# Loading an output weight by plain transfers and casting it on ScalarE, in a hybrid decoder layer

**Trace summary.** One profiled execution on the slowest core, in us unless ns is written; L12 is line 12 of the kernel. 1 busy time (PEld: TensorE's weight loads), 2 busy tenths in 40 slices (PEclk: granted clock), 3 DMA queues, 4 the chain that ended last, 5 costly groups with the idle time before them and its releaser, 6 DMA issues.

```text
span 397.3 us, 7314 instructions; the slowest of 8 cores (389.0 to 397.3 us)
## 1 busy us (share of the span) xinstructions
PE 334.9 (84%) x2418; PEld 168.3 (42%) x2418; DVE 241.5 (61%) x466; ACT 163.7 (41%) x350; POOL 72.7 (18%) x135
## 2 busy tenths in 40 slices
PE   0389397877999968995999999887999999979991
PEld 0234154434575434442554444333554444444540
DVE  0823633488997622368799731487698731578965
ACT  3543133694131332496152333870262214871322
POOL 5701560102300420101200331001101301001011
PEclk9999798998999987999899999995999999999997
DMA  7996999999996392992310179973000549400014
GB/s 194 269 269 199 287 265 242 193 243 242 241 181 126 102 318 48 235 277 34 81 52 0 69 203 158 243 227 54 0 2 1 209 119 235 180 2 0 2 53 159
DMA packets 26484, 59.75 MB, mean 150 GB/s; under 512 B 3280, under 2 KB 12128, under 8 KB 26432
## 3 DMA queue, kind: packets, MB, share of 16 engines
q1 hardware_dynamic: 17856, 39.26, 34.4%
q0 software_dynamic: 7728, 19.34, 23.5%
q10 hardware_dynamic: 864, 0.69, 0.6%
HBM read 57.38 MB, written 12.34 MB: 175 GB/s over the span
## 4 chain that ended last, share of the span: by engine, by line
PE 58%; DVE 15%; DMA 12%; issue 7%; SPq 3%; ACT 2%; DVEq 1%; ACTq 1%; POOL 0%; POOLq 0%
PE pb L410 30%; PE pb L498 13%; DMA stg<-w_in 6%; PE pb L422 3%; DMA ud<-ubuf 3%; PE pb L524 2%; PE pb L442 2%; DVE p L1008 2%; DMA u<-uds 2%; DMA u<-ud 2%; SPq L382 2%; PE pb L398 1%; DVE hT L968 1%; PE pb L510 1%; DVE cb L1034 1%
## 5 line engine op out<-in xcount | busy, mean ns | idle before, releaser
L410 PE MATMUL pb<-hT,win 128*128 128x512 bf16 x800 | 191.0, 395 | 8.9 <-DVE cvh L1036 6.5
L410 PEld LDWEIGHTS pb<-hT,win 128*128 128x128 bf16 x800 | 78.6, 101 | 106.9 <-issue 27.8
L498 PE MATMUL pb<-wout,u 128*128 128x512 bf16 x256 | 57.1, 379 | 0.8 <-DVE u L1080 0.5
L804 ACT ACTIVATE yq<-stg 128x1024 bf16<-128x1024 f32 x17 | 18.0, 1059 | 56.2 <-DVE stg L1103 56.2
L498 PEld LDWEIGHTS pb<-wout,u 128*128 128x128 bf16 x256 | 24.7, 98 | 30.9 <-issue 3.0
L999 DVE TENSOR_REDUCE nmx<-pb 128x2 f32<-128x512 f32 x32 | 20.6, 686 | 21.5 <-PE pb L433 21.4
L1103 DVE TENSOR_TENSOR stg<-stg,pb 128x512 f32<-128x512 f32 x34 | 22.8, 685 | 13.5 <-PE pb L498 13.1
L771 ACT ACTIVATE p<-pb,nmx 128x256 bf16<-128x256 f32 x64 | 29.9, 503 | 2.6 <-DVE nmx L999 2.5
L398 PE MATMUL pb<-idb,xh 128*128 128x128 bf16 x136 | 12.1, 241 | 22.2 <-DVE xh L948 22.2
L1094 DVE SCALAR_TENSOR_TENSOR stg<-stg,rs,gfin 128x1024 f32<-128x1024 f32 (+1 forms) x18 | 21.9, 1223 | 10.4 <-POOL rs L1323 10.3
L1320 POOL TENSOR_SCALAR rs<-ss 128x1 f32<-128x1 f32 x17 | 5.0, 291 | 122.9 <-ACT yq L804 122.9
(11 more groups left out here) (146 smaller groups left out, 421.3 us busy)
## 6 DMA issues: line engine op xcount, KB each, us to landing
stg<-xp SPq DMA_DIRECT2D x16, 512.0 KB, 13.2
xpr<-xp SPq DMA_DIRECT2D x14, 512.0 KB, 9.7
stg<-w_in SPq DMA_DIRECT2D x13, 512.0 KB, 12.6
yp<-stg POOLq DMA_DIRECT2D x12, 512.0 KB, 3.2
u<-ud SPq DMA_DIRECT2D x27, 135.0 KB, 4.7
win<-w_in POOLq DMA_DIRECT2D x3, 1024.0 KB, 35.1
stg<-w_mem SPq DMA_DIRECT2D x4, 512.0 KB, 13.8
wout<-w_out POOLq DMA_DIRECT2D x1, 2048.0 KB, 43.0
```

Source lines behind the costliest of these rows:

```text
L410: i = pe.matmul(p[:], lhsT=win[:, c, k, :], rhs=hT[b % 2][:, k, :], start=(k == 0), stop=(k == 7))
L498: i = pe.matmul(banks[t, half][:], lhsT=o[:, k, t * 128:(t + 1) * 128], rhs=wout[:, k, half * 512:(half + 1) * 512], start=(k == 0), stop= ...
L804: act.activation(out=yq[2], in_=x_res((b, t))[0], func=AF.Square, accum_out=ss2[:, n % 4:n % 4 + 1]).then_inc(c_sq2, 1)
```

**Timings so far.**

- median of 3 runs: 401.91 us (401.82 to 402.31)
- the profiled execution: 398.91 us, span of its slowest core 397.3 us
- TensorE (PE) busy: 334.9 us, 84% of the span
- ScalarE (ACT) busy: 163.7 us, 41%
- VectorE (DVE) busy: 241.5 us, 61%
- share of the DMA engines, 60 to 120 us: 1.05, 1.06, 1.05, 1.05, 1.05, 1.09 for each 10 us
- TensorE busy, 80 to 130 us: 7.66, 8.57, 10.00, 10.00, 10.00 us of each 10 us
- ScalarE busy, 80 to 120 us: 9.22, 4.02, 1.23, 3.67 us of each 10 us
- `w_out` transfer of GpSimd: issued at 76.7 us, landed 43.0 us later
- weighted sum over V of block 0 (L453): TensorE starts it at 100.46 us
- first output projection (L498): TensorE starts it at 121.2 us; on another core it waited 1.6 us for `w_out`

**Computes.**

```
h    = rmsnorm(x, g_norm)
proj = h @ w_in                          # columns: bg cg v za | ab gb zb | q zx
out_a = bg * dwconv3(cg * v) * silu(za)
u     = ab * sigmoid(gb)
out_b = silu(layernorm(dwconv31(u))) * silu(zb)
out_x = softmax(q k^T / 8) v * silu(zx)  # 4 heads, 256 memory tokens
y     = rmsnorm(x + concat(out_a, out_b, out_x) @ w_out, g_final)
```

**Patch.**

`w_out` is loaded by SyncE in eight plain f32 transfers of 512 KB, through slots 0 to 3 of `stg`, each slot twice. ScalarE casts each to bf16: two after the softmax step of tile 1 of block 0, two after that of tile 2, four after the second gate of group A. The first four loads are issued ahead of the last two loads of x tiles for block 1, the others behind them, each once its slot has been cast. The residual tiles of block 0 now wait for the last four casts, and the output projection waits for all eight. The transfer of GpSimd is gone.

```diff
+WO_SLOT = [i % 4 for i in range(8)]
+        def wo_loaded(i):
+            s = WO_SLOT[i]
+            return d_w[s], 16 * (WSLOT.count(s) + i // 4 + 1)
...
-                    on.wait_ge(d_wout, 16)
+                    on.wait_ge(c_wo, 8)
...
+            def cast_wo(i):
+                on.wait_ge(*wo_loaded(i))
+                act.activation(out=wout[:, i, :], in_=stg[:, WO_SLOT[i], :], func=AF.Copy).then_inc(c_wo, 1)
...
                 for t in range(3):
                     exps(b, t)
                     conv_out(b, t)
                     if t == 1:
                         copy_cg(b, 0)
+                    if b == 0 and t:
+                        cast_wo(2 * t - 2)
+                        cast_wo(2 * t - 1)
                 exps(b, 3)
                 if nxt:
                     square_x(*nxt[2])
                 gate_a(b, 0)
                 copy_cg(b, 1)
                 if nxt:
                     square_x(*nxt[3])
                 gate_a(b, 1)
+                if b == 0:
+                    for i in range(4, 8):
+                        cast_wo(i)
                 if g0 is not None:
                     exps_s(g0 + 1)
                 copy_cg(b, 2)
...
-                if b == 0:
-                    pool.dma_start(out=wout[:], in_=w_out[:, :, :], max_dma_last_dim=4096).then_inc(d_wout, 16)
...
+            def load_wo(i):
+                if i < 4:
+                    for n in range(17):
+                        if WSLOT[n] == i:
+                            on.wait_ge(*w_cast(n))
+                else:
+                    on.wait_ge(c_wo, i - 3)
+                sp.dma_start(out=stg[:, WO_SLOT[i], :], in_=w_out[:, i, :]).then_inc(d_w[WO_SLOT[i]], 16)
...
             def load_res(b, t):
                 if n < 4:
-                    on.wait_ge(*w_cast(12 + n))
+                    on.wait_ge(c_wo, 5 + n)
...
             sp.dma_start(out=gfin[:], in_=g_final.partition_broadcast(128)).then_inc(d_gfin, 16)
             for b in range(4):
...
+                if b == 0:
+                    for i in range(4):
+                        load_wo(i)
                 for k in NEXT[b][2:]:
                     load_x(*k)
+                if b == 0:
+                    for i in range(4, 8):
+                        load_wo(i)
                 for t in range(4):
                     load_res(b, t)
```

More of the change, by code:

```diff
@@ L228, in build_nc @@
         c_first = sem("act_first")
+        c_wo = sem("wout_cast")
         g_set, g_self, g_w4 = sem("pool_set"), sem("pool_self"), sem("conv_taps")
-        d_idf, d_gfin, d_cst, d_sca, d_scb, d_wout, d_zero = (sem("dma_" + n) for n in ("ident", "gfin", "cst", "sca", "scb", "wout", "zero"))
+        d_idf, d_gfin, d_cst, d_sca, d_scb, d_zero = (sem("dma_" + n) for n in ("ident", "gfin", "cst", "sca", "scb", "zero"))
         d_x = [sem("dma_x%d" % i) for i in range(4)]
```

**Effect.** Slower: a run takes 3.2% more time than it did.

The changed kernel took 414.61 us (413.64 to 416.61), the kernel before in the same comparison 401.87 us (401.19 to 402.31). The ratio is 1.0325, 95% interval 1.0284 to 1.0366: slower, by 12.7 us in the medians.

The account below looks back on a forecast made before the run. TensorE's static list was taken to hang on ScalarE and VectorE through block 0's softmax, without gaps from 100 us on. Casts waiting for loads lose about 10 us, gaps return about 1 us: 411 us, range 405 to 417.

Parts of the forecast that it names:

- The last leg of the forecast path: Block 0, from the fourth cast (about 102 us) through x tile, square, gate and VectorE to TensorE's weighted sum near 111 us.
- the removed transfer was nearly off the path: GpSimd's transfer landed at 119.7 us for a projection started at 121.2 us; one core waited 1.6 us for it.
- the loads would land at about 89, 93, 97 and 101 us: SyncE's queue in block 0's softmax: first four loads, behind g_final at 85.3 us, land 3.9 us apart per 512 KB.
- a cast takes about 1.06 us: ScalarE: each of the 8 added casts takes about as long as the square over the same tile, 1.06 us.
- the weighted sum would start at 111 us, held by the gate: TensorE, block 0: gate near 107.5 us delays VectorE by 12 us; weighted sum starts near 111 instead of 100.46 us.
- gaps would give back about 1 us: Whole kernel: of the loss of about 10 us, gaps give back about 1 us.
- The way to the other side: SyncE's queue faster without GpSimd's transfer: loads land before 83 us, casts cost some 1 us, 1.6 us wait saved: 401.3 us; faster 0.06.

**Why the prediction was right, and where its terms were off.**

The prediction was 411 us in a range of 405 to 417 us, slower with a chance of 0.88; the time was 414.61 us against 401.87 us. The direction and the cause held. The last leg of the forecast path, from the fourth cast to TensorE's weighted sum, was another one than forecast, and longer.

**The main cause** is where the first four loads and casts stand in two in-order lists, and not the work of casting. On core 5 ScalarE's casts wait 11.9 us among the softmax steps of block 0 for loads that the busy queue brings late; the exponentials of tile 3 come 18.6 us later than before, and TensorE's weighted sum 16.5 us. The x tile that the next gate needs is queued behind the same loads. With the x tiles ahead of the loads and the casts behind the gates, the loss was 0.68% (409.08 us against 406.12 us for the kernel before on that chip), where the change had cost 3.25% on another chip. Moving only the casts left 2.59% (416.84 us), some 3 us of it a new wait of the last four casts; moving only the x tiles ahead left 3.44% (420.14 us). So either place alone is enough, but each by its own wait: casts among the softmax steps hold tile 3, and with the casts out of the way VectorE waits 9.2 to 15.3 us for the gate, whose x tile stands behind the loads. Eight casts that wait for no load cost 0.12% (-0.06% to 0.29%).

**That the removed transfer was nearly off the path** was right: GpSimd's transfer had landed at 119.7 us for a projection at 121.2 us, and on the four cores that waited for it before the wait was 0.3 to 2.2 us. The projection came 13.2 us later in the median of the cores.

**That the loads would land at about 89, 93, 97 and 101 us** was right in the median of the cores, where the first cast started at 89.2 us and the fourth at 100.5 us. On core 5, from which the forecast was made, they started at 94.20 and 104.16 us. The term that failed there was the start: `g_final`, with the four loads queued behind it, was taken to land at 85.3 us as before, and landed at 90.4 us. From one execution to the other its landing moved by -3.0 to 5.5 us on the eight cores and by 1.0 us in their median, so there is some luck in how closely the forecast fits the median. The pace on core 5 was right or a little too slow: the first cast followed 3.8 us behind `g_final`, and the next three came 3.3 us apart on average, where 3.9 us had been put. The Trainium skill, page "DMA: Bandwidth & Descriptors", section "Queues, rings and completion order", says that each DMA engine takes turns between the queues that have work, packet by packet; by that, SyncE's loads share the engines with GpSimd's weight transfers. The trace agrees as far as it goes: from 70 to 100 us on this core after the change, packets of GpSimd's queue took 58.5% of the engines' time and those of SyncE's queue 41.2%, so both were served in that stretch; the order of single packets it does not show.

**That a cast takes about 1.06 us** was right: 1.05 us in the median of eight. The Trainium skill, page "ScalarE: Activation LUTs", section "What ACT_TABLE_LOAD costs", gives 186 ns plus 0.833 ns per element for an activation with immediate scale and bias, which makes an estimate of 1.04 us for 1024 elements.

**That the weighted sum would start at 111 us, held by the gate**, was too early, and the path was wrong. The forecast went from the fourth cast through the x tile, its square and the gate to VectorE. But when the gate ended, at 110.65 us on core 5, VectorE was still at the work behind tile 3; it took the gate at 111.35 us without a wait, and so on every core. What held the weighted sum ran from the fourth cast over the exponentials of tile 3 and VectorE's work on them to TensorE: TensorE waited 3.84 us for a copy that VectorE made at 109.08 us, and then had the layer norm sums, eight matmuls that took 3.57 us, two groups of transposes and eight more that took 1.89 us to run. From the end of the fourth cast to the weighted sum this took 11.7 us (105.2 to 116.9 us) on core 5 and 10.9 to 12.3 us on the eight cores, where the forecast had left 9 us (102 to 111 us). On core 5 the later fourth load adds about 3 us to that. In the medians, where the loads came as forecast, the weighted sum started at 112.8 us (99.0 us before), so there the leg is the whole of the miss. Of the leg, a small part is TensorE's clock. From the layer norm sums to the weighted sum TensorE took 7.3 us on core 5 (109.6 to 116.9 us), and 6.7 us before the change (93.8 to 100.5 us). Its granted clock there was 0.66 to 0.76 from 80 to 120 us, where before it had been 0.83 to 1.00; between its two levels, 1.2 and 2.4 GHz, it sat at the lower one for much of a stretch in which it waited 6.75 and 3.84 us. The Trainium skill, page "TensorE: Matmul & The Clock Gate", section "What's actually happening", says that the throttled state is the default and that activity releases it; the two durations of eight matmuls of one form agree, 3.57 us soon after the wait of 3.84 us and 1.89 us some 5 us later.

**That gaps would give back about 1 us** failed on core 5, where the weighted sum was 16.5 us late and so was the projection. In the median of the cores 0.6 us came back (13.8 us late, then 13.2 us), on the cores that no longer waited for GpSimd's transfer.

**The way to the other side**, loads that land before 83 us because GpSimd's transfer is gone, did not come about: the first cast began at 85.46 us on the earliest core and at 94.20 us on the latest, after waits of 3.9 to 9.3 us. Before the change GpSimd's transfer had stood behind three others in its own queue, issued at 54.3 to 55.8 us on core 5, the slowest of which took 47.4 us to land, until 102 to 103 us; the DMA engines' busy share from 70 to 100 us was 1.04 to 1.07 both before and after. So taking it out relieved nothing that shows before that. It relieved the time after: the DMA engines were busy for 0.04 of the stretch from 110 to 120 us, in which no engine waited for a load.

**What to carry to other kernels.**

Before a load is moved from one queue to another, look at what stands in the new queue at that moment and at what will now stand behind it: here 2 MB were put ahead of a tile that a gate was waiting for. Then ask of each late step whether anything waits for it: the gate came 18 us late, yet nothing waited for it, as another step held the engines longer. A conversion that waits for a load belongs in an in-order engine's list only where that load is sure to have landed; its own 1.06 us matters little beside the wait. When two lists were changed, undo each alone and both together: here neither alone helped much, as each left the other's wait in force, and only the pair showed the cause.

**What was not expected of the hardware.**

The DMA engines, saturated until 100 us, were almost idle a little later, with a busy share of 0.04 from 110 to 120 us on core 5 against 1.09 there before: the loss is in the main a matter of the order of the bytes and not of their number. Within one execution the cores differed by 14 us in span (400.9 to 415.0 us), and the kernel before took 401.87 us on one chip and 406.12 us on another, 1.1% more, so that only ratios taken on the same chip could be read against each other.
